# Gated scan output turned to channels by DMA transposes instead of matmuls

## The diff under test

The gated tile goes to `yc_tm`, which takes the place of `vn_tm` (the normed gating input of the second branch, read for the last time before), instead of into one of two small buffers. SyncE then issues one DMA transpose per tile, SBUF to SBUF, 128 x 512 in bf16, behind its last state stores of the layer. The 32 matmuls of a layer with the identity and the eight evictions are gone, and so is VectorE's wait for a free small buffer. The branch product of pairs 32 to 47 waits for all eight transfers.

```diff
-        vn_tm = aview(1, "p (t c) -> p t c", t=NT)
+        vn_tm = yc_tm = aview(1, "p (t c) -> p t c", t=NT)
         su_fm = yb_fm = aview(2, "p (g t) -> p g t", g=4)
         q_fm = yc_fm = aview(3, "p (g t) -> p g t", g=4)
...
+        yc_ld = sig("yc_ld", per=8, step=16)
...
-        YCT = {18: 0, 19: 1, 21: 2, 23: 3, 25: 4, 27: 5, 29: 6, 30: 7}
-        YCE = {19: 0, 20: 1, 22: 2, 24: 3, 26: 4, 28: 5, 30: 6, 31: 7}
...
@@ TensorE, branch product of a pair @@
                 else:
-                    q.wait_ge(ev(l, "yc", 6))
-                    q.wait_ge(ev(l, "yc", 7))
+                    q.wait_ge(yc_ld.at(l, 7))
...
@@ TensorE, behind the scan @@
                     if i in ADA_PAIR[l]:
                         ada(*ADA_PAIR[l][i])
-                    if i in YCT:
-                        t = YCT[i]
-                        ps = tile(("yc", l, t), ev(l, "yc", t))
-                        q.wait_ge(d_yc.at(l, t))
-                        for hd in range(4):
-                            m = mm(ps[:, hd * 128:(hd + 1) * 128], tmp_b[t % 2][:, hd * 128:(hd + 1) * 128], ident_bf[:])
-                        m.then_inc(p_yct.sem, 1)
...
@@ ScalarE, behind the scan @@
-                    if i in YCE and YCE[i] % 2:
-                        t = YCE[i]
-                        copies(l, "yc", p_yct, lambda t: yc_fm[:, :, tok(t)], (t,))
...
@@ VectorE, behind the scan @@
                         q.wait_ge(a_o.at(l, t))
-                        if t > 1:
-                            q.wait_ge(p_yct.at(l, t - 2))
-                        tt(tmp_b[t % 2][:], hn, o_tm[:, t, :], ALU.mult).then_inc(d_yc.sem, 1)
-                    if i in YCE and YCE[i] % 2 == 0:
-                        copies(l, "yc", p_yct, lambda t: yc_fm[:, :, tok(t)], (YCE[i],))
+                        tt(yc_tm[:, t, :], hn, o_tm[:, t, :], ALU.mult).then_inc(d_yc.sem, 1)
...
@@ SyncE, end of a layer @@
                 for slot in (2, 3):
                     for dr in range(2):
                         state_out(slot, dr)
+                for t in range(NT):
+                    q.wait_ge(d_yc.at(l, t))
+                    s_.dma_start_transpose(out=yc_fm[:, :, tok(t)], in_=yc_tm[:, t, :]).then_inc(yc_ld.sem, 16)
```

More of the change, by code:

```diff
@@ L292, in build_program @@
         D_EV = [("kf", 0), ("kf", 2), ("q", 0), ("q", 2), ("v", 0), ("v", 2), ("kf", 4), ("kf", 6), ("q", 4), ("q", 6), ("kt", 0),
-                ("kt", 2), ("v", 4), ("v", 6), ("kt", 4), ("kt", 6)] + [(st, i) for st in ("xp", "su", "yc") for i in range(0, 8, 2)]
+                ("kt", 2), ("v", 4), ("v", 6), ("kt", 4), ("kt", 6)] + [(st, i) for st in ("xp", "su") for i in range(0, 8, 2)]
         A_EV = [("kf", 1), ("kf", 3), ("q", 1), ("q", 3), ("v", 1), ("v", 3), ("kf", 5), ("kf", 7), ("q", 5), ("q", 7), ("kt", 1),
@@ L297, in build_program @@
         A_EV += [("su", 1), ("su", 3), ("d", 0), ("d", 1), ("su", 5), ("d", 2), ("d", 3), ("d", 4), ("d", 5), ("su", 7), ("d", 6), ("d", 7)]
-        A_EV += [("ya", i) for i in range(8)] + [("yc", i) for i in (1, 3, 5, 7)]
+        A_EV += [("ya", i) for i in range(8)]
         consts = sig("consts", step=16)
@@ L319, in build_program @@
         p_bc = sig("p_bc", per=1)
-        p_sgu, p_d, p_ya, p_s, p_o, p_yct = (sig(n, per=8) for n in ("p_sgu", "p_d", "p_ya", "p_s", "p_o", "p_yct"))
+        p_sgu, p_d, p_ya, p_s, p_o = (sig(n, per=8) for n in ("p_sgu", "p_d", "p_ya", "p_s", "p_o"))
         p_up, p_nd = sig("p_up", per=2 * NJ), sig("p_nd", per=2 * NJ)
@@ L530, in build_program @@
                     assign_ada(*ADA_PAIR[l][i])
-                if st == "pair" and i in YCT:
-                    assign_unit(l, "yc", YCT[i])
             for i in range(16):
@@ L1030, in copies @@
                     src = bank(st, l, i)
-                    if st == "yc":
-                        src = src.rearrange("p (h s) -> p h s", h=4)
                     copy(dst(i), src, scale(i) if scale else None).then_inc(a_ev.sem, 1)
```

## What the kernel has to compute

```python
    h = h * lax.rsqrt(jnp.mean(h * h, axis=-1, keepdims=True) + EPS) * g_mlstm...
    y = jax.nn.sigmoid(o_pre.astype(f32)) * h.reshape(B, T, D_MLSTM)      # y_c, (tokens, 512)
...
    branches = jnp.einsum('btrc,rcd->btrd', ys, w_branch)                 # contracts y_c's channels
    merged = jnp.sum(gates * branches, axis=2)
    x = x + gt1 * (merged @ w_out)
```

## Where the time went without the edit

| | before |
|---|---|
| time, median of 3 | 2151.75 us (lowest 2151.51) |
| profiled execution, its own time | 2152.36 us |
| its span on the slowest core | 2150.8 us (cores 2143.1 to 2150.8) |
| PE busy | 2060.3 us, 96% of the span |
| DVE / ACT / POOL busy | 55% / 35% / 10% |
| share of the chain that ended last: PE / DVE / issue / DMA / ACT | 82% / 7% / 5% / 3% / 2% |
| mean granted clock of TensorE | 0.990 of full speed |
| queue of the weight loads (q0), share of the 16 DMA engines | 61.2% |
| queue of SyncE's transfers (q1), share of the 16 DMA engines | 4.5% |

### One profiled run, no edit

One profiled execution on the slowest core, in us unless ns is written; L12 is line 12 of the kernel. 1 busy time (PEld: TensorE's weight loads), 2 busy tenths in 40 slices (PEclk: granted clock), 3 DMA queues, 4 the chain that ended last, 5 costly groups with the idle time before them and its releaser, 6 DMA issues.

```text
span 2150.8 us, 33541 instructions; the slowest of 8 cores (2143.1 to 2150.8 us)
## 1 busy us (share of the span) xinstructions
PE 2060.3 (96%) x11022; PEld 1003.4 (47%) x11230; DVE 1193.0 (55%) x2393; ACT 754.4 (35%) x1511; POOL 220.1 (10%) x420
## 2 busy tenths in 40 slices
PE   3999999999999999999999999999999999999998
PEld 2554444444454544444445544444445544444445
DVE  2387766662458785654337867565344877552112
ACT  3344425420245432531043542443023443253102
POOL 1001110111001000111100100011200100000100
PEclk6999999999999999999999999999999999999999
DMA  9638795899536655599924855579953575545612
GB/s 183 124 109 159 123 172 88 137 159 168 91 60 147 110 92 86 85 169 157 154 39 109 158 86 90 80 120 162 166 96 69 125 131 79 78 74 75 106 22 79
DMA packets 75944, 243.04 MB, mean 113 GB/s; under 512 B 10240, under 2 KB 11776, under 8 KB 75776
## 3 DMA queue, kind: packets, MB, share of 16 engines
q0 software_dynamic: 59904, 213.02, 61.2%
q1 hardware_dynamic: 15872, 27.85, 4.5%
HBM read 422.31 MB, written 12.65 MB: 202 GB/s over the span
## 4 chain that ended last, share of the span: by engine, by line
PE 82%; DVE 7%; issue 5%; DMA 3%; ACT 2%; DVEq 0%; POOL 0%; SPq 0%; ACTq 0%; POOLq 0%
PE psum L639 82%; DVE s_C L1225 2%; DMA s_arena<-x 1%; DVE s_ftiles L1225 1%; DMA s_wslot<-w_ada 1%; DMA s_wslot<-w_in 1%; ACT s_arena L974 0%; ACT s_u_fm L974 0%; DVE s_C L1228 0%; ACT L974 0%; DVE s_arena L1232 0%; DVE s_arena L1228 0%; DVEq L93 0%; DVE s_vw_ext L1225 0%; ACT s_ftiles L974 0%
## 5 line engine op out<-in xcount | busy, mean ns | idle before, releaser
L639 PE MATMUL psum<-s_u_fm,s_wslot 128*128 128x512 bf16 x4249 | 975.7, 380 | 22.7 <-DMA s_wslot<-w_in 8.9
L639 PEld LDWEIGHTS psum<-s_u_fm,s_wslot 128*128 128x128 bf16 x4352 | 420.4, 98 | 507.9 <-issue 32.1
L639 PE MATMUL psum<-s_arena,s_wslot 128*128 128x512 bf16 x2002 | 476.8, 379 | 3.5 <-DVE s_arena L1232 1.1
L639 PEld LDWEIGHTS psum<-s_arena,s_wslot 128*128 128x128 bf16 x2048 | 200.4, 98 | 242.9 <-issue 3.5
L974 ACT ACTIVATE s_ftiles<-psum 128x512 f32<-128x512 f32 x224 | 133.7, 597 | 376.6 <-PE psum L639 376.5
L1228 DVE SCALAR_TENSOR_TENSOR s_x_fm<-psum,s_modfm,s_x_fm 128x512 f32<-128x512 f32 x128 | 95.6, 750 | 295.9 <-PE psum L639 295.9
L974 ACT ACTIVATE s_tmpb<-psum 128x512 bf16<-128x512 f32 x256 | 151.7, 596 | 252.5 <-PE psum L639 247.1
L639 PE MATMUL psum<-s_wslot,s_u_fm 128*128 128x512 bf16 x994 | 229.1, 379 | 1.6
L1266 DVE SCALAR_TENSOR_TENSOR s_wslot<-s_wslot,s_crep 128x1024 bf16<-128x1024 bf16 x144 | 173.1, 1219 | 25.7 <-DMA s_wslot<-w_adaT 25.6
L974 ACT ACTIVATE s_ftiles<-s_x_fm 128x512 bf16<-128x512 f32 x108 | 63.5, 621 | 297.4 <-DVE s_x_fm L1228 297.4
L974 ACT ACTIVATE s_arena<-psum 128x512 bf16<-128x512 f32 x144 | 83.7, 593 | 197.1 <-PE psum L639 196.8
(11 more groups left out here) (150 smaller groups left out, 1709.5 us busy)
## 6 DMA issues: line engine op xcount, KB each, us to landing
s_wslot<-w_in POOLq DMA_DIRECT2D x104, 512.0 KB, 9.7
s_wslot<-w_ff POOLq DMA_DIRECT2D x104, 512.0 KB, 8.3
s_wslot<-w_adaT POOLq DMA_DIRECT2D x72, 512.0 KB, 11.0
s_wslot<-poolm POOLq DMA_DIRECT2D x36, 512.0 KB, 6.1
s_wslot<-w_ada POOLq DMA_DIRECT2D x24, 512.0 KB, 15.4
s_wslot<-w_branch POOLq DMA_DIRECT2D x24, 512.0 KB, 8.9
s_arena<-w_ff POOLq DMA_DIRECT2D x24, 512.0 KB, 18.6
c_out<-s_Cout SPq DMA_DIRECT2D x32, 258.0 KB, 8.9
```

Source lines behind the costliest of these rows:

```text
L639: return t_.matmul(out, lhsT=lhsT, rhs=rhs, start=start, stop=stop)
```

## Expected

TensorE was taken to bound the stretch where the change acts. From 2151.75 us, 12.4 us of removed products and idle time went off and some 5 us of waits came on: about 2144 us, range 2134 to 2178.

## On the chip

New time over old: 1.0052, so slower.

| | before | after |
|---|---|---|
| undisturbed runs, lowest and highest | 2151.22 to 2151.95 us | 2162.09 to 2163.71 us |
| ratio | 1 | 1.0052 (95% interval 1.0036 to 1.0068) |
| span of core 3 | 2147.4 us | 2161.5 us |
| granted clock of core 3 | 0.992 | 0.985 |

The change made the kernel about 11 us slower, half a per cent.

The account below looks back on a forecast made before the run.

Parts of the forecast that it names:

- Where TensorE stands: Between 247 and 289 us TensorE bounds the stretch, running gate and branch products with each transposed tile in that row.
- What the removed work was worth: On TensorE, 32 tiles at 0.22 us, 7.0 us, plus 5.4 us idle, mostly for VectorE's output tile: 12.4 us go.
- The landing in layers 1 to 3: Last transfer, later layers: 6 to 7 us beside weight loads against about 5.2 us slack, so 1 to 2 us wait each.
- the first seven transfers taken as hidden in every layer: Each layer's first seven transfers, spread over some 35 us, should be hidden; only the last has to land within the slack.
- The strongest rival: Eight transposing transfers in turn at 8.9 us need 71 us against 41: 30 us a layer, about 2262 us; over-2%-slower chance 0.13.

## Looking back

### Why the prediction was wrong

It said 2144 us, 8 us faster. It was 2162 to 2164 us, 11 us slower, inside the stated range of 2134 to 2178 but on the other side.

- **Where TensorE stands: right.** TensorE bounds the stretch, and taking the turned tiles out of its row brought time back in every layer.
- **What the removed work was worth: right in kind, too small.** The prediction took 7.0 us for the products that turn the tiles plus 5.4 us of idle time for VectorE's tile, 12.4 us. The two traces, aligned instruction by instruction, show 15.6 to 16.2 us on cores 0 to 2 and 18.0 us on core 3, of which 3.1 us was a shorter wait for weights and a clock that did not fall. One reason is that the idle time that is listed starts at the modelled end of the group before, not when the next product could have started. On core 3 before, in layer 1:

```profile
767.15 1.03 PE L639 MATMUL psum<-s_arena,s_wslot 128*128 128x512 bf16 x4
768.87 0.38 PE L639 MATMUL psum<-s_ident_bf,s_tmpb 128*128 128x128 bf16 x4 [0.69 <-DVE s_tmpb L1225]
769.10 1.24 PE L639 MATMUL psum<-s_u_fm,s_wslot 128*128 128x512 bf16 x5
```

  Without a tile in between, the next product starts 0.86 us behind such a branch product, at 768.01; here it started at 769.10. This tile cost 1.09 us, not 0.69 + 0.22 = 0.91, and a gap of under 0.17 us doesn't show in the list at all.
- **The landing in layers 1 to 3: near in size, by luck.** One to two us of wait a layer were predicted, from a landing of 6 to 7 us against 5.2 us between VectorE's last tile and the first product that reads the result. The waits were 1.9, 2.9 and 2.5 us on core 3, but both terms were off and their errors cancelled. The last transfer landed 4.5 to 5.6 us after the tile was written, and the slack was only 2.3 to 2.7 us: it had been read from layer 0 of the kernel before, and in the later layers TensorE had waited for that last tile and turned it, which it no longer did. Not foreseen was the clock either: behind the waits of layers 2 and 3, part of the work ran at 1.2 GHz, which cost 1.5 us each.
- **The step that failed: the first seven transfers taken as hidden in every layer, and so one small wait for all four.** "The first seven transfers are spread over some 35 us and should be hidden" held in layers 1 to 3, where the weight queue has gaps. In layer 0 the conditioning weights keep the DMA engines full: the weight queue alone had 101% of their time on core 3 before, against 44% in layer 1. There each of the first four transposes, of 512 packets of 256 bytes, took about 12 us, as every small packet waited for a 4 KB packet of weights; SyncE was held up to 13 us by an issue, and the last tile, written at 279.6 us, was not issued before 301.9 us and landed 21 us after TensorE was free for it. Its own landing took 4.7 us, less than the 6 to 7 us allowed, beside a weight queue that was nearly empty by then: what was late was its turn. For all waits the sum had 5 us; on core 3 they came to 29.7 us, and the lower clock behind them to 4.4 us more.
- **The strongest rival was close in mechanism.** It said that transposing transfers run one behind the other at 8.9 us each and give 30 us of wait a layer, because transposing is slow. They did run one behind the other, the first four some 12 us apart with a wait of 21 us, but in layer 0 only, and plain copies in packets as small did the same. The wait ended at 21 us and not later as the weight queue ran nearly empty once TensorE stood still; the last four then landed within 2.1 us.

The main cause of the slowdown is the wait of 21.0 us in layer 0 and some 2 us at the lower clock behind it. On core 3 layer 0 lost 17.8 us net, while the three later layers gained 1.7 us net. Shown by: with matmuls put back in layer 0 alone the kernel took 2146.5 to 2147.2 us, 6 us below the kernel before. With the transposes kept and the 16 conditioning loads of layer 0 left out, the layer's wait was gone. That the long wait comes from the number of packets, and not from the bytes or the transposing, is shown by plain copies of the same 128 KB a tile: in 1 KB packets the wait was 2.7 us and the kernel took 2137.6 us, in 256-byte packets 18.4 us and 2154.5 us. The transposing added a second, smaller loss: another 8 us up to the 2162 to 2164 us of the changed kernel, on core 3 most of it in the later layers.

What is open: about 4 us of the 8.9 us in which a 1 KB-per-packet copy landed beside the full weight queue, and why the transposes of the later layers made core 3 wait 7.2 us in all where the 256-byte copies cost next to none. The trace narrows the second. Beside idle engines a transpose landed in 2.5 us and a 256-byte copy in 2.3 us. In layers 2 and 3 the last transpose's data packets had all started 2.0 us after its issue, but the last of its 4-byte packets started only 5.2 and 4.5 us after it, with a weight load under way since 2.9 and 1.7 us. A transpose had 32 such packets and a copy 16; that this is the reason is not shown.

### What to carry to other kernels

A small transfer beside a full DMA queue is to be costed in packets, not in bytes: packets per engine times the time of one packet of the other queue, and what a transfer takes there in any case. A 128 x 512 transpose in bf16 had 32 packets per engine, and with 0.34 us for a 4 KB packet of weights that is an estimated 11 us, where a copy in 1 KB packets had 8; some 7 us came on top for a first transfer. When several such transfers follow each other, the last one waits for its turn. Before moving work from TensorE to the DMA engines, look at the queues' shares in each stretch where the transfer will stand and not at the mean of the span (61.2% here, while the stretch in layer 0 had 101% and that in layer 1 had 44%); the form of this change that left the full stretch alone was 6 us faster than the kernel before. And slack is to be read layer by layer and as it will be after the change: 5.2 us were counted, 2.3 to 2.7 us were there.

### What the runs showed of the hardware

- Two queues that both had work shared the 16 engines one packet each in turn, though one had packets of 4 KB and the other of 256 bytes: 1619 and 1619 packets in 35 us, with 5.87 and 0.39 MB. When the weight queue ran nearly empty, the other moved 2313 packets in 7 us.
- SyncE was held by the issue itself when its earlier transfers weren't through: 12.98 us for a transpose (1.26 us at the median) and 10.97 us for a plain copy in 256-byte packets (0.59 us). A wait of TensorE for a transfer can thus be a wait for one that has not yet been issued.
- A transpose and a plain copy with packets of the same size were much alike beside full engines: 18.2 and 17.9 us to the landing of the first, 21.0 and 18.4 us of wait. The Trainium skill, "Advanced Engine Details and Errata", section "DMA Advanced Topics", says that transposing DMAs are as fast as regular ones on this chip. The trace agrees nearly where the regular one has packets as small and the engines are full or idle (2.5 and 2.3 us beside idle ones). It doesn't against the copy in 1 KB packets, which made TensorE wait 2.7 us, nor in the later layers, where the last transpose landed after 4.5 to 5.6 us and the last 256-byte copy after 2.3 to 2.6 us.
- TensorE's clock after a wait: 1.00 after 1.86 us of idleness, 0.80 and 0.66 on the mean of the next stretch after 2.9 and 2.5 us, 0.50 for the first 4 us after 21 us. But in the kernel before eight products behind 1.95 us of idleness took 3.43 us and not 1.89, so the length of the wait alone does not tell which.
